# Conditioning fused with the input projection, and the attention preamble spread over the engines with its first loads in the Fourier stage

### What is the reference?

```python
def adaln(cvec, w_mod, b_mod):                      # cvec: c_ctx or c
    m = jax.nn.silu(cvec) @ w_mod + b_mod           # w_mod: (1024, 6*1024)
    return [t[:, None, :] for t in jnp.split(m, 6, axis=-1)]

def latent_layer(x, mods, ckv_ctx, kpe_ctx, ang, lp):   # x: (1, 2048, 1024)
    shift1, scale1, gate1, shift2, scale2, gate2 = mods
    h = rmsnorm(x, norm1_g) * (1.0 + scale1) + shift1
    proj = h @ w_in                                 # q latent 256 | kv latent 128 | k_pe 32 | f_in 512
    q = rmsnorm(q_lat, q_norm_g) @ w_uq             # 8 heads x (64 + 32)
    ckv = rmsnorm(kv_lat, kv_norm_g)
    # rotary on the 32 parts; keys: 512 cached context + 2048 latent
    k_nope, v = concatenate(decompress(ckv_ctx, w_ukv), decompress(ckv, w_ukv))
    attn = softmax((q_nope k_nope^T + q_pe k_pe^T) * 96**-0.5) @ v
    fmix = real(fft2(f_in by 8 groups of 64)) @ w_fmix
    x = x + gate1 * (concatenate([attn, fmix]) @ w_out)
    h2 = rmsnorm(x, norm2_g) * (1.0 + scale2) + shift2
    x = x + gate2 * expert_choice(h2, ...)          # 16 SwiGLU experts, capacity 2n/16
    return x
# context_layer: the same for 256 prompt tokens, without rotary and cache
# y = rmsnorm(x, final_g); the context's ckv and k_pe are outputs too
```

### What was edited?

The conditioning block is gone; its instructions run in the input projection's block. Its weight blocks lie in tiles that are written later (the Fourier input, the latent and rope keys), its PSUM banks are the projection's, its loads are issued in turns with the pieces of w_in and ahead of most of them, and VectorE splits pieces 0 to 4 between the blocks. Each block's sums are transposed one block later. Silu stands first on ScalarE, the rope tables are issued behind the cast of the fifth piece, and TensorE waits for the copies of the cache only ahead of the first state transposes. The weight and queries of context attention, and the first weight and query group of latent attention, are loaded by the Fourier block. In latent attention's preamble the rope rows and ones rows move from VectorE to ScalarE (first key buffer) and GpSimd (second), the low rope rows of both buffers to GpSimd, and the five v units are placed between the first score chunks.

```diff
-        modulation(nc, a, pers)
...
-            fourier(nc, a, pers)
-            context_attention(nc, a, pers)
+            pers["a_w_ukv"] = sbm("w_ukv_head", [P, NOPE + VH])
+            pers["a_q_group"] = sbm("q_group", [QK, 4, P])
+            with ExitStack() as early:
+                pers["c_w_ukv"] = early.enter_context(nc.sbuf_tensor("c_w_ukv", [P, H, NOPE + VH], F32))
+                pers["c_qT"] = early.enter_context(nc.sbuf_tensor("c_qT", [QK + 1, H, CTX], F32))
+                pers["c_loaded"] = early.enter_context(nc.semaphore("c_loaded"))
+                pers["a_w_loaded"] = mid.enter_context(nc.semaphore("a_w_loaded"))
+                pers["a_q_loaded"] = mid.enter_context(nc.semaphore("a_q_loaded"))
+                pers["sems"] += [pers["c_loaded"], pers["a_w_loaded"], pers["a_q_loaded"]]
+                fourier(nc, a, pers)
+                context_attention(nc, a, pers)
...
-            pe.wait_ge(silu_done, 1)
-            for n in range(NB):
-                pe.wait_ge(w_loaded[n], 16)
-                if n >= NPS:
-                    pe.wait_ge(block_read, n - NPS + 1)
-                for k in range(DK):
-                    last = nc.tensor.matmul(mp[n % NPS][0:2, 0:BC], scol[:, :, k], wm[n][:, k, :],
-                                            start=(k == 0), stop=(k == DK - 1))
-                last.then_inc(block_done, 1)
-            pe.wait_ge(block_read, NB)
-            for q in range(SEGS * DK):
-                last = nc.tensor.transpose(v_ps[:, 2 * q:2 * q + 2], mrow[:, q * P:(q + 1) * P], ident[0:2, 0:2])
-            last.then_inc(modT_done, 1)
...
+        v_ps, mp = pa_ps, [q_ps[0], q_ps[1], pf_ps, sT_ps]
...
+        wm = [F[:, 4 * n:4 * n + 4, :].rearrange("p a (b c) -> p (a b) c", c=BC) for n in range(4)]
+        wm += [v[:, 0:DK * BC].rearrange("p (k c) -> p k c", c=BC) for v in (ckvT, kpeT)]
+        wm += wm[0:2]
...
-            load_x(0)
...
+            def load_block(n):
+                if n >= 6:
+                    sp.wait_ge(block_done, n - 5)
+                sp.dma_start(wm[n], w_m[:, :, n * BC:(n + 1) * BC]).then_inc(mw_loaded[n], 16)
+
+            for n in range(3):
+                load_block(n)
+                if n == 1:
+                    load_x(0)
             for i, (k, w, hi, _) in enumerate(pieces):
+                if i + 3 < NB:
+                    load_block(i + 3)
...
+            act.wait_ge(vecT_copied, 1)
+            nc.scalar.activation(scol[:], vcol[:, 0:2 * DK].rearrange("p (c k) -> p c k", c=2), ACT.Silu)\
+                .then_inc(silu_done, 1)
...
-            act.dma_start(cs[:], a["k_rope_cos"].rearrange("(n p) r -> p n r", p=P)).then_inc(rows_loaded, 16)
-            act.dma_start(sn[:], a["k_rope_sin"].rearrange("(n p) r -> p n r", p=P)).then_inc(rows_loaded, 16)
...
-            act.wait_ge(cT_done, 1)
-            nc.scalar.copy(ckvT[:, 0:PAST], sT_ps[:]).then_inc(cT_read, 1)
             for i, (k, w, hi, _) in enumerate(pieces):
-                if i == EARLY:
+                if i == 7:
                     modulate(0)
+                    act.wait_ge(cT_done, 1)
...
+                if i == 4:
+                    for rows, table in ((cs, "k_rope_cos"), (sn, "k_rope_sin")):
+                        act.dma_start(rows[:], a[table].rearrange("(n p) r -> p n r", p=P)).then_inc(rows_loaded, 16)
...
+            def w_rest(i):
+                k, w, hi, lo = pieces[i]
                 dve.wait_ge(whi_done, i + 1)
                 split_lo(nc.vector, lo[:, k, :], raw[i % WR][:, 0:w], hi[:, k, :]).then_inc(wlo_done, 1)
+
+            nc.vector.memset(t["neg_half"][:], -0.5).then_inc(half_set, 1)
+            dve.wait_ge(vecT_done, 1)
+            nc.vector.tensor_copy(vcol[:], v_ps[:, 0:VEC_ROWS]).then_inc(vecT_copied, 1)
+            for n in range(NB):
+                if 4 <= n:
+                    w_rest(n - 4)
+                    if n == NB - 1:
+                        w_rest(4)
+                dve.wait_ge(block_done, n + 1)
+                nc.vector.tensor_copy(mrow[:, n * BC:(n + 1) * BC], mp[n % NPS][0:2, 0:BC]).then_inc(block_read, 1)
+                if n == 2:
+                    scale(0)
+            dve.wait_ge(vecT_copied, 1)
+            dve.wait_ge(modT_done, 1)
+            bias = vcol[:, VEC_BIAS:VEC_BIAS + SEGS * DK].unsqueeze(2).to_broadcast([P, SEGS * DK, 2])
+            nc.vector.tensor_tensor(mods[:, 0:SEGS * DK, :],
+                                    v_ps[:, 0:2 * SEGS * DK].rearrange("p (q k) -> p q k", k=2), bias, ALU.add)\
+                .then_inc(biased, 1)
+            dve.wait_ge(biased, 1)
+            scaled_gain(nc.vector, Chain(dve, chain, 2, 0).link, gs1, mods, vcol, 1, 2)
+            modulate(0)
+            for i in range(5, len(pieces)):
+                w_rest(i)
+                if i == 6:
+                    dve.wait_ge(cT_done, 2)
+                    nc.vector.tensor_copy(kpeT[NOPE:QK, 0:PAST], qT_ps[NOPE:QK, :]).then_inc(cT_read, 1)
...
+            def mods_transposed(n):
+                pe.wait_ge(block_read, n + 1)
+                for q in range(n * BC // P, (n + 1) * BC // P):
+                    last = nc.tensor.transpose(v_ps[:, 2 * q:2 * q + 2], mrow[:, q * P:(q + 1) * P], ident[0:2, 0:2])
+                return last
...
+            pe.wait_ge(silu_done, 1)
+            for n in range(NB):
+                pe.wait_ge(mw_loaded[n], 16)
+                for k in range(DK):
+                    last = nc.tensor.matmul(mp[n % NPS][0:2, 0:BC], scol[:, :, k], wm[n][:, k, :],
+                                            start=(k == 0), stop=(k == DK - 1))
+                last.then_inc(block_done, 1)
+                if n >= 1:
+                    mods_transposed(n - 1)
+            transpose_x(0)
+            mods_transposed(NB - 1).then_inc(modT_done, 1)
+
             pe.wait_ge(cache_loaded, 32)
...
-            pe.wait_ge(cT_read, 2)
...
+                    if is_int(m) and m == 0:
+                        pe.wait_ge(cT_read, 2)
...
+            sp.dma_start(t["c_w_ukv"][:], a["w_ukv"][0].rearrange("c (h d) -> c h d", h=H)).then_inc(t["c_loaded"], 16)
+            for i in range(CT):
+                sp.dma_start(t["c_qT"][0:QK, :, i * P:(i + 1) * P], a["s_q"][i]).then_inc(t["c_loaded"], 16)
+            sp.dma_start(t["a_w_ukv"][:], a["w_ukv"][0][:, 0:NOPE + VH]).then_inc(t["a_w_loaded"], 16)
+            sp.dma_start(t["a_q_group"][:], a["s_q"][CT:CT + 4, :, 0, :].rearrange("n p q -> p n q"))\
+                .then_inc(t["a_q_loaded"], 16)
...
-            sp.dma_start(wt[:], a["w_ukv"][0].rearrange("c (h d) -> c h d", h=H)).then_inc(loaded, 16)
-            for i in range(CT):
-                src = a["s_q"][i].rearrange("p h q -> p h q")
-                sp.dma_start(qc[0:QK, :, i * P:(i + 1) * P], src).then_inc(loaded, 16)
...
+        FIRST_V = {2 * i + 1: NC + i for i in range(UNITS - NC)}
...
-            load_w(0)
-            for g in two:
-                load_q(0, g, 0)
-            sync.wait_ge(constants, 8)
+            load_q(0, 1, 0)
+            sync.wait_ge(k_ropes, 2)
+            sync.wait_ge(k_rests, 2)
...
-            for u in range(UNITS):
+            for u in range(NC):
                 pe_unit(pe, u, 0, first_ps[u % 4], min(u, 3))
-            pe.wait_ge(constants, 8)
+            pe.wait_ge(k_ropes, 1)
             for s in range(A0):
                 pe_chunk(pe, 0, s)
+                if s in FIRST_V:
+                    pe_unit(pe, FIRST_V[s], 0, first_ps[FIRST_V[s] % 4], 3)
+            pe.wait_ge(constants, 2)
             pe_row(pe, 0, 0, UNITS)
+            pe.wait_ge(k_ropes, 2)
+            pe.wait_ge(k_ones, 1)
+            pe.wait_ge(k_rests, 1)
...
+                    if is_int(j) and j == 0 and s == GH * NS:
+                        pe.wait_ge(k_ones, 2)
+                        pe.wait_ge(k_rests, 2)
...
+            nc.scalar.copy(khi[0][NOPE:QK, :], rope).then_inc(k_ropes, 1)
+            act.wait_ge(constants, 1)
+            nc.scalar.copy(khi[0][QK:QK + 1, :], ones[QK:QK + 1, 0:1].broadcast_to([1, KL])).then_inc(k_ones, 1)
             for u in range(UNITS):
                 act_unit(act, u, 0, 0, first_ps[u % 4])
             act_q(act, 0, 1)
             act_row(act, 0, 0)
+            act.wait_ge(k_rests, 2)
...
-            for s in two:
-                split_hi(nc.vector, khi[s][NOPE:QK, :], rope).then_inc(constants, 1)
-                nc.vector.tensor_copy(khi[s][QK:QK + 1, :], ones[QK:QK + 1, 0:1].broadcast_to([1, KL]))\
-                    .then_inc(constants, 1)
-            for u in range(UNITS):
+            for u in range(NC):
                 dve_unit(dve, u, 0, 0, first_ps[u % 4])
-            dve.wait_ge(constants, 6)
-            for s in two:
-                split_lo(nc.vector, klo[s][NOPE:QK, :], rope, khi[s][NOPE:QK, :]).then_inc(constants, 1)
             for s in range(A0):
                 dve_chunk(dve, 0, s)
+                if s in FIRST_V:
```

(98 more changed lines are left out.)

### What did one profiled run look like?

How to read it: one execution, slowest core, us unless ns; L and a number is a source line. 1 busy time by engine, 2 the same in 40 slices (tenths; PEclk the granted TensorE clock), 3 DMA queues, 4 the chain that set the end, 5 groups by cost and what they waited for, 6 DMA issues and landing times. The chain is left out here.

```text
span 2786.7 us, 45759 instructions
## 1 busy us (share of the span) xinstructions
PE 2514.6 (90%) x13598; PEld 2084.3 (75%) x13599; DVE 1880.2 (67%) x3334; ACT 1489.5 (53%) x2694; POOL 1237.3 (44%) x1149
## 2 busy tenths in 40 slices
PE   5999777999999999999999799983499999999990
PEld 3899764687878787878787678862388989989880
DVE  2444474788888888888888644338767667676653
ACT  2444232578877787878787622221055555455433
POOL 0333200578777777878788623322011222212214
PEclk8999898899999999999999999985599999999995
DMA  6222200000000000000000133332178778787747
GB/s 214 66 72 71 68 13 25 19 23 22 24 23 23 22 23 23 23 22 23 22 22 26 55 109 111 113 111 51 32 206 209 208 180 225 182 205 209 180 105 288
DMA packets 248596, 254.03 MB, mean 91 GB/s; under 512 B 20800, under 2 KB 212272, under 8 KB 248176
## 3 DMA queue, kind: packets, MB, share of 16 engines
q1 hardware_dynamic: 227872, 202.35, 24.1%
q0 software_dynamic: 10752, 38.05, 6.5%
q10 hardware_dynamic: 9808, 11.68, 1.2%
HBM read 196.15 MB, written 56.07 MB: 91 GB/s over the span
## 5 line engine op out<-in xcount | busy, mean ns | idle before, releaser
L129 POOL TENSOR_TENSOR probT_lo<-probT,probT_hi 128x512 fp32r<-128x512 f32 x640 | 818.7, 1288 | 249.9 <-ACT probT_hi L1455 211.6
L1259 DVE TENSOR_REDUCE chunk_max<-A_ps 128x1 f32<-128x512 f32 x640 | 437.0, 684 | 147.3 <-PE A_ps L1251 134.6
L1452 ACT ACTIVATE probT<-S_ps 128x512 f32<-128x512 f32 x640 | 382.1, 597 | 194.1 <-PE S_ps L1361 160.5
L1514 DVE TENSOR_TENSOR sum_ps<-sum_ps,probT 128x512 f32<-128x512 f32 x608 | 417.8, 687 | 10.5 <-ACT probT L1452 9.9
L1455 ACT CAST probT_hi<-probT 128x512 fp32r<-128x512 f32 x640 | 397.4, 621 | 20.3
L2194 POOL DMA_INDIRECT s_acc<-ys,idx x48 | 79.9, 1664 | 463.5 <-DVE ys L2327 395.3
L1251 PE MATMUL A_ps<-k_hi,q_hi 96*128 96x512 f32 x640 | 263.4, 415 | 12.6 <-DVE k_lo L129 7.6
L1399 PE MATMUL O_ps<-probT_hi,v_hi_lo 128*128 128x512 f32 x640 | 265.4, 415 | 0.0
L1359 PE MATMUL S_ps<-q_hi,k_hi 97*128 97x512 f32 x640 | 259.9, 406 | 3.4 <-issue 2.3
L1401 PE MATMUL O_ps<-probT_lo,v_hi_lo 128*128 128x512 f32 x640 | 254.9, 398 | 1.5 <-POOL probT_lo L129 1.5
L1360 PE MATMUL S_ps<-q_lo,k_hi 96*128 96x512 f32 x640 | 255.2, 399 | 0.0
(11 more groups left out here) (393 smaller groups left out, 5893.2 us busy)
## 6 DMA issues: line engine op xcount, KB each, us to landing
w_piece<-in_w_e_gate SPq DMA_DIRECT2D x64, 512.0 KB, 6.5
w_piece<-in_w_e_up SPq DMA_DIRECT2D x64, 512.0 KB, 7.3
w_piece<-in_w_e_down SPq DMA_DIRECT2D x64, 512.0 KB, 7.2
kpeT<-in_w_mod SPq DMA_DIRECT2D x32, 512.0 KB, 3.8
s_rows<-row SPq DMA_DIRECT2D x18, 520.0 KB, 3.0
s_acc<-kpeT SPq DMA_DIRECT2D x18, 512.0 KB, 2.6
z<-s_acc SPq DMA_DIRECT2D x18, 512.0 KB, 7.3
wm<-in_w_mod SPq DMA_DIRECT2D x8, 1024.0 KB, 11.8
```

Of the source, the lines that this page charges most:

```text
L129: return eng.tensor_tensor(lo, src, hi.bitcast(F32), ALU.subtract)
L1259: nc.vector.reduce_max(mx[:, i, c:c + 1], A_ps[s % 2][:], AX.X).then_inc(max_done, 1)
L1452: nc.scalar.activation(prob[s % RING][:], S_ps[s % 2][:], ACT.Exp, scale=SCALE).then_inc(exp_done, 1)
L1514: ins = nc.vector.tensor_tensor(sum_ps[:], sum_ps[:], prob[s % RING][:], ALU.add)
```

### How long did it take before?

| | before |
|---|---|
| median of 3 runs | 2791.17 us (2791.15 to 2793.0) |
| the profiled execution | 2788.48 us, span 2786.7 us |
| TensorE matmul busy | 2514.6 us (90%) |
| VectorE busy | 1880.2 us (67%) |
| ScalarE busy | 1489.5 us (53%) |
| GpSimd busy | 1237.3 us (44%) |
| granted TensorE clock, mean over the span | 0.934 |
| 0 to 41 us: TensorE busy, clock, DMA share, GB/s | 30.85 us, 1.00, 0.66, 208 |
| 41 to 56 us: the same | 1.97 us, 0.54, 0.86, 236 |
| 480 to 490 us: the same | 8.47 us, 0.50, 0.27, 79 |

### What was predicted before the run?

TensorE's waits ahead of the first projection, context attention and the latent preamble were taken as the limit; savings of 13 + 7 + 8 = 28 us, the rest moving forward whole, gave 2763 us, range 2754 to 2774.

### What happened to the run time?

Faster: a run takes 1.3% less time than it did.

The median is 2756.93 us (2752.27 to 2762.7, 4 runs) against 2792.09 us before (2791.15 to 2795.92, 4 runs); the ratio is 0.9873, 95% interval 0.985 to 0.9895, so the kernel is 35 us faster. The profiled execution took 2754.96 us, span 2753.2 us, against a span of 2786.7 us: 33.5 us less. One execution of all that follow, of the kernel with the spread preamble alone, took 3898.17 us at a granted clock of 0.605 and is left out of that kernel's ratio.

What follows compares the result with a forecast made beforehand.

Steps and rivals of the forecast that it cites:

- the three places: First stage up to the Fourier stage, context attention, and latent attention's preamble: 13, 7 and 8 us saved.
- the reason that they add: Steady loops and expert stage are unchanged and move forward whole, so 13 + 7 + 8 = 28 us is saved.
- the first and the third term: First stage, 13 us saved (10 to 16); latent attention's preamble, 8 us saved (5 to 11).
- the last step of the path: Latent attention's preamble: ScalarE's first exponential waits for GpSimd's rests, ending near 496, so the first product comes near 500.
- Conditioning and projection: First stage: loads started among the conditioning blocks shorten the 21.7 us hand-over to the first projection matmul; 13 us saved.
- the gains come some 5 us later: First stage: about 11 MB in the first 40 us, at roughly 290 GB/s, puts the last block near 40 us.
- the 4 us of modulation: First stage: modulate(0) itself stays, about 4 us from its first activation to the first matmul.
- Context attention: Of TensorE's 10.7 us idle, 7.4 lie between load issue and first matmul; nearly all of that goes, 7 us.
- Preamble: Latent attention: chunks start near 468 instead of 480.3, first product near 500 instead of 508.6; 8 us saved.
- The mechanism: Latent attention's preamble: chunk-maximum matmuls start at 480.3 behind VectorE's rope copies, ten unit splits and two 32-row rests.
- The strongest way to the slower side: GpSimd's rests three times slower, some 25 us, and rope tables stalling ScalarE 8 us: about 2798 us; slower 0.03.

### Why was the prediction right, and where its terms were off?

The forecast was 2763 us (2754 to 2774), faster with 0.93: 13 us up to the Fourier stage, 7 in context attention and 8 in the preamble of latent attention, all kept to the end. Measured: 2756.93 us against 2792.09 us, 0.9873 of before. The direction, the three places and the reason that they add were right; the first and the third term were too small, by 4.1 and 5.4 us, and in the preamble the last step of the path was wrong. That the time lies in the range is in part luck: with 1.1 us in the Fourier stage the measured stages save 39.1 us, which alone would give about 2753 us, and the stages behind, whose instructions are unchanged, took 5.6 us longer in the profiled pair.

**The main cause.** Three stretches, each ahead of a barrier, became shorter, and everything behind moved forward whole: 17.1 us up to the Fourier stage (340.07 to 322.99), 7.5 us in context attention (44.96 to 37.48) and 13.4 us in the preamble of latent attention (49.65 to 36.23). They are separate: with the fusion alone the kernel took 2779.7 us against 2794.0 and the Fourier stage began at 322.5 us; with the early loads alone the kernel took 2788.9 us and context attention 37.7; with the spread preamble alone the kernel took 2787.6 us and the preamble 39.1.

**Conditioning and projection: forecast 13 us (10 to 16), measured 17.1.** The forecast let the gains come some 5 us later, as the first 40 us would carry 11 MB at about 290 GB/s, and kept the 4 us of modulation behind them. That held for the first projection matmul, which was to come near 49 us and came at 47.85 (61.70 before), although the first 41 us carried 13 MB, at 316 GB/s (the block loads of before ran at about 350 GB/s from 6 to 27 us): the two errors offset each other. It missed what followed. The first tile's 24 latent matmuls took 6.0 us instead of 8.1: TensorE no longer waited 1.0 us for the last low part, and the granted clock was at 0.50 for 2.6 us instead of 4.3. About 1.2 us more went up to the Fourier stage, which is within the scatter: with the first stage of before it began at 340.07, 340.15 and 342.33 us in three kernels, with the fused one at 322.47, 322.99 and 325.25.

Of the cause, too, the forecast told a part. With x and the weight pieces loaded only behind conditioning, the fused kernel still began the Fourier stage at 331.9 us: overlap is worth 8.9 us, and 8.1 stay without it. Some of these 8.1 lay in two waits of the old order which hid each other: ScalarE was issuing loads until 52.6 us and TensorE waited for the cache until 51.3. With nothing fused and the rope tables issued later the kernel took the same time (ratio 1.0); with the cache wait moved too, the first matmul came at 53.9 us and the Fourier stage at 336.3, 3.8 us earlier. These differences carry the scatter of 2 to 3 us. The last 4 us of the 8.1 were not separated.

**Context attention: forecast 7 us, measured 7.5.** Loads that stood between a barrier and the first matmul were off it when issued 68 us ahead.

**Preamble: forecast 8 us (5 to 11), measured 13.4.** The mechanism was right: VectorE's queue ahead of the chunks set the length. Chunks were to begin about 9 us behind the preamble's begin and began at 7.6 (21.3 before); the first scores were to be ready 22 us behind that and were, at 462.98. The step that missed is the last. The forecast put GpSimd's two low parts at the end of the path: the first exponential waits for them, and so the first product comes about 41 us after the begin. It came at 36.2. GpSimd was a little faster than forecast (11.3 us for both instead of 12.6) and held the first exponential back by some 0.7 us, but the first product did not wait for that: TensorE took four groups of scores one after another, busy for 8.14 of the last 8.20 us, and the product stood behind them. From scores to product it took 6.5 us, where the forecast had 10.

What the preamble gained lies ahead of its first chunk, 13.7 us. From there to the first product it took 28.3 us before and 28.6 after, although the five v units now stand between the chunks. What made room for them is the clock, of which the forecast says nothing. Stretches of the kernel before, where TensorE waited for VectorE's low parts and then ran the chunks (length, busy time of TensorE, its weight loads, VectorE, ScalarE and GpSimd, then the granted clock, DMA share and GB/s):

```profile
470.00:480.00 10.00, 2.68 (x24) 2.54 (x23) 8.12 (x6) 2.00 (x5) 3.84 (x1) 0.79 0.00 0
480.00:490.00 10.00, 8.47 (x13) 3.66 (x13) 7.66 (x13) 0.00 (x0) 0.00 (x0) 0.50 0.27 79
490.00:500.00 10.00, 8.55 (x16) 3.52 (x16) 8.21 (x14) 0.49 (x1) 0.00 (x0) 0.50 0.00 0
```

The granted clock fell to 0.50, the 1.2 GHz level of 2.4, behind 10 us in which TensorE was busy for 2.7. After the change chunks and v units begin without that hole and have 1.00 for the first 9 us (the second line is the row of scores ahead of the first product):

```profile
440.80:450.00 9.20, 8.52 (x52) 6.76 (x51) 8.58 (x17) 2.23 (x6) 0.00 (x0) 1.00 0.00 1
...
461.30:469.50 8.20, 8.14 (x33) 6.77 (x33) 4.48 (x7) 4.76 (x8) 8.06 (x5) 0.65 0.34 98
```

The Trainium skill, page "TensorE: Matmul & The Clock Gate", section "What's actually happening", says that the gate knows half and full rate and goes by how busy the array has lately been; these rows agree. With the two low parts put back on VectorE in front of the chunks, the hole came back (TensorE busy for 1.6 of 7.7 us), the clock was 0.50 for the next 22 us, and the first product came 46.4 us after the begin, 10.2 later for 5.55 us of moved work: the third chunk began 5.7 us later, from there to the first scores it took 22.7 us instead of 18.5 at the lower clock, and 0.3 us went behind. So moving the low parts is the largest part of the 13.4; the early loads add 2.9, which they bring only together with the spreading (49.8 us with the loads alone, 49.65 before).

**The strongest way to the slower side** was a GpSimd slowed threefold by VectorE, 25 us, and rope tables that stall ScalarE by 8 us (on top of 2763 us that is 2796, not the 2798 given). Neither happened: the two low parts took 11.3 us beside VectorE's maxima, and ScalarE stood for 2.5 us between two casts while it issued the rope tables. The contention is real in the kernel before, where GpSimd's query split of 1.26 us took 3.84 beside VectorE's low parts. The Trainium skill, page "SBUF — State Buffer", section "Who interferes with whom", says that a VectorE instruction with two SBUF inputs contends with a GpSimd instruction that reads SBUF, and that a tensor_reduce never does; the 3.84 and the 11.3 us agree.

**5.6 us given back behind the preamble.** From the first product on, the profiled execution after is 5.6 us longer than that of before, with the same instructions: about 3.1 in the attention steps, 2.4 in the expert stage. In the steps it is the clock. Two groups of steps in the kernel before, then the same two in the kernel after:

```profile
544.25:580.20 35.95, 35.95 (x162) 27.61 (x162) 29.78 (x49) 27.34 (x47) 26.85 (x22) 0.96 0.07 21
918.00:952.78 34.78, 34.78 (x156) 25.66 (x155) 29.96 (x49) 27.64 (x47) 26.90 (x22) 1.00 0.07 22
```

```profile
505.16:539.54 34.38, 34.38 (x162) 26.49 (x161) 29.75 (x49) 27.37 (x47) 26.93 (x22) 1.00 0.07 22
878.93:915.24 36.31, 36.31 (x156) 26.78 (x155) 29.93 (x49) 27.64 (x47) 26.85 (x22) 0.95 0.07 21
```

A group takes 1.5 us more where the clock dips, and the dips fall on other groups in each kernel. That is scatter between executions and no cost of the change. The stretch that took 987.2 us before and 990.3 after took 987.0 to 993.1 us in the profiles of four other kernels that leave these steps and the preamble's work as before (the fusion alone, the early loads alone, and the two with waits moved and nothing fused). From the first load of the output projection's weight to the load of the last norm's gain, which holds the expert stage, it took 1145.5 us before and 1147.9 after, and 1145.1 to 1148.4 in those four. The kernel before itself took 2785.9 to 2798.5 us in 19 runs. So the median can show 35.2 us where these two executions show 33.5 and the stages ahead 39.1; the interval of the ratio is 29 to 42 us.

### What carries over to other kernels?

Work that only prepares a stage is worth moving for what it does to the engine that waits: here 5.55 us of VectorE work in front of TensorE's chunks cost 10.2 us, since TensorE idled and then ran at half clock. A row in which one engine waits for another is not yet a step of the path: ScalarE stood 2.5 us ahead of its first exponential, and the first product did not wait for it. When one wait is taken away and nothing is gained, look for a second that ends within a microsecond or two of it, and move both before the idea is dropped. An engine that issues loads is not free while it issues, 11.1 us here: what is needed late can be issued behind the compute that others wait for.

### What was not expected of the hardware?

- Issuing the two rope tables (288 KB each, in rows of 128 bytes) held ScalarE for 8.6 us of the 11.1 us in which it issued six loads; 0.39 and 2.96 us were enough for the same two tables in the kernel after, where ScalarE issues them 32 us behind its other loads.
- In the preamble GpSimd's cast of 32 rows by 2560 columns took 2.31 us, as long as ScalarE's 2.32 (with the spread preamble alone); VectorE's took 1.48 in the kernel before.
- VectorE's two low parts took 6.62 us with a GpSimd split beside them (in the kernel before) and 5.55 us without (put back in front of the chunks).
